# Cross-attention with the values as the stationary operand and two chunks of probabilities moving, and the gate weights loaded in two parts

### Which function is being tuned?

```python
h = rmsnorm(x, g_pre);  z = h @ w_in            # z split into u, v, ga, xb, gb, q, gc
out_a = chunk_spatial_gate(u, rmsnorm(v), w_s, b_s) * silu(ga)      # w_s: 4 heads, 128x128, lower triangle
xc = causal_conv(xb);  r = sigmoid(xc @ w_a + b_a);  i = sigmoid(xc @ w_x + b_x)   # block-diagonal w_a, w_x
out_b = rg_lru(xc, r, i) * silu(gb)
s = einsum('nthd,nshd->nhts', q, k) * 64 ** -0.5   # 4 heads of 64, 256 memory tokens
out_c = einsum('nhts,nshd->nthd', softmax(s), v_mem) * silu(gc)
y = x + rmsnorm(concat(out_a, out_b, out_c) @ w_out, g_post)
```

### Which lines change?

The values become the stationary operand. `v_z[mt]` holds for each head three blocks of 64 columns: for an even head zeros, hi, lo; for an odd one lo, hi, zeros. Two slices of 128 columns of it are the weights. The probabilities of two chunks, side by side, move: 256 columns. The product comes out already transposed. Even heads have their main part in PSUM partitions 0 to 63 and their corrections in 64 to 127, odd heads the other way round. So the result is not transposed any more; ScalarE copies the corrections across the halves (`corrections`, 2 instructions for a pair of chunks), and VectorE adds them and multiplies by the gate (`attended`, 3 instructions for a pair). As rows can't be scaled in that layout, the probabilities are divided by their sum before they are transposed (ScalarE, 4 instructions for a chunk, after VectorE's reciprocal). The transposes of the probabilities move behind `gemm` group 1, and the values stand behind group 2 of every second tile. `split_q` moves ahead of the copies of the transposed probabilities. VectorE's reciprocal moves ahead of its evacuation of group 0, the remainders of the probabilities behind that of group 1. GpSimd writes the zero blocks with four small instructions at the start. `ones` shares the memory of `fix`.

To make room, `gate_w` is split: `gate_w0` (two blocks, for `gates(0, g)`) is loaded where `gate_w` was; `gate_w12` (five blocks, 640 KB) and `wsT` share the memory of `pT_lo`, and are loaded once `gemm(12, 0)` is done, ahead of tile 14's weights on SP's queue. GpSimd masks `wsT` after `low_w(13)`, ahead of `times_rstd(0)`. The first transpose of v waits for the last `attended`; before, it was the second transpose that waited for the last L1131. VectorE's loop over tiles 5 and 6 is written out.

```diff
+        gate_w0 = sb("gate_w0", [P, 2, 2, P])
+        with nc.sbuf_tensor("gate_w12", [P, 2, len(GATE_PAIRS) - 2, P], F) as gate_w12, \
+             nc.sbuf_tensor("wsT", [P, AH, P], F) as wsT:
+            pass
+        pT_lo = sb("pT_lo", [P, 2048], R)
...
+        v_z = [over("v_z0", Z0 + 8 * TT + 2048, [P, NH, 3 * HD]), over("v_z1", XR0, [P, NH, 3 * HD])]
...
-            sp.dma_start(wsT[:, :, :], d["wsT"]).then_inc(wsT_in, 16)
-            sp.dma_start(gate_w[:, :, :, :], d["gate_w"]).then_inc(gatew_in, 16)
+            sp.dma_start(gate_w0[:, :, :, :], d["gate_w"][:, :, 0:2, :]).then_inc(gatew_in, 16)
...
             for m in (12, 13, 14, 15):
+                if m == 14:
+                    sp.wait_ge(z_done, 3 * 12 + 1)
+                    sp.dma_start(gate_w12[:, :, :, :], d["gate_w"][:, :, 2:, :]).then_inc(gatew_in, 16)
+                    sp.dma_start(wsT[:, :, :], d["wsT"]).then_inc(wsT_in, 16)
                 sp.wait_ge(wlo_done, m - 1)
                 load_w(m, m % 2)
...
+            def values():
+                for h in range(NH):
+                    even = h % 2 == 0
+                    main, low = (slice(HD, 3 * HD), slice(0, 2 * HD))[::1 if even else -1]
+                    out = ps[:, 6 + h // 2, (h % 2) * 256:(h % 2 + 1) * 256]
+                    for mt in range(MT):
+                        x = 2 * h + mt
+                        pe.matmul(out, v_z[mt][:, h, main], pT_hi[h // 2][:, x % 4, :],
+                                  start=(mt == 0), stop=False, skip_group_check=True)
+                        last = pe.matmul(out, v_z[mt][:, h, low], pT_lows[:, x, :],
+                                         start=False, stop=(mt == 1), skip_group_check=True)
+                last.then_inc(pv_done, 1)
...
                     gemm(m, 0, u)
+                    gemm(m, 1, u)
                     for b in range(2):
-                        pe.wait_ge(p_done, s * 4 + (2 + 2 * b))
+                        pe.wait_ge(pn_done, s * 4 + (2 + 2 * b))
...
                     gemm(m, 2, u)
-                    pe.wait_ge(attn_done, s + 1)
-                    for t in range(2):
-                        last = pe.transpose(ps[:, 7, t * P:(t + 1) * P],
-                                            attn[:, t * P:(t + 1) * P], ident[:, :])
-                    last.then_inc(attnT_done, 1)
+                    if u == 1:
+                        pe.wait_ge(pTlo_done, i * 4 + 4)
+                        values()
...
-                if c == 1:
-                    pe.wait_ge(c_done, 8)
+                if c == 0:
+                    pe.wait_ge(c_done, NPAIR)
...
+            def corrections(pair):
+                act.wait_ge(pv_done, pair + 1)
+                act.activation(fix[0:HD, :, :], ps[HD:P, 6:8, 0:256], ACT.Copy).then_inc(fix_done, 1)
+                act.activation(fix[HD:P, :, :], ps[0:HD, 6:8, 256:512], ACT.Copy).then_inc(fix_done, 1)
...
+                act.wait_ge(rsum_done, s + 1)
+                for h in range(NH):
+                    act.activation(probs[:, h * NM:(h + 1) * NM], probs[:, h * NM:(h + 1) * NM], ACT.Copy,
+                                   scale=rsum[:, h:h + 1]).then_inc(pn_done, 1)
+                if after is not None:
+                    split_q(after, 1 - u)
...
             split_tile(12)
-            attention(7)
+            attention(7, 1)
+            corrections(NPAIR - 1)
...
             low_w(13, 1)
+            pool.wait_ge(wsT_in, 16)
+            pool.affine_select(out=wsT[:, :, :], in_=wsT[:, :, :], compare_op=ALU.is_ge, fill=0.0, base=0,
+                               pattern=[[0, AH], [1, P]], channel_multiplier=-1).then_inc(w_masked, 1)
...
+            def attended(pair):
+                dve.wait_ge(fix_done, 2 * pair + 2)
+                own.mark(dve.tensor_tensor(fix[0:HD, :, :], ps[0:HD, 6:8, 0:256], fix[0:HD, :, :], ALU.add))
+                own.link(dve.tensor_tensor(fix[HD:P, :, :], ps[HD:P, 6:8, 256:512], fix[HD:P, :, :], ALU.add))
+                cols = mixT[:, 6:8, pair * 2 * P:(pair + 1) * 2 * P]
+                dve.tensor_tensor(cols, fix[:, :, :], cols, ALU.mult).then_inc(c_done, 1)
```

More of the change, by code:

```diff
@@ L103, in build @@
         rows = sb("rows", [P, AW + 8])
-        gate_w = sb("gate_w", [P, 2, len(GATE_PAIRS), P])
-        wsT = sb("wsT", [P, AH, P])
-        ident, ones = sb("ident", [P, P]), sb("ones", [P, P])
+        gate_w0 = sb("gate_w0", [P, 2, 2, P])
[3 more added lines that the diff above has]
+        pT_lo = sb("pT_lo", [P, 2048], R)
+        ident = sb("ident", [P, P])
         eps = sb("eps", [P, 1])
-        attn = sb("attn", [P, NM])
+        fix = sb("fix", [P, 2, 2 * P])
+        ones = fix[:, 0, 0:P]
         par = sb("par", [P, N_PAR])
@@ L454, in _, with gate_of @@
                         last.then_inc(pTp_done, 1)
[L455 to L466, removed]
-                    gemm(m, 2, u)
-                    pe.wait_ge(attn_done, s + 1)
-                    for t in range(2):
-                        last = pe.transpose(ps[:, 7, t * P:(t + 1) * P],
-                                            attn[:, t * P:(t + 1) * P], ident[:, :])
-                    last.then_inc(attnT_done, 1)
+                    gemm(m, 2, u)
+                    if u == 1:
+                        pe.wait_ge(pTlo_done, i * 4 + 4)
+                        values()
+            def gate_of(x):
+                return gate_w0 if x < 2 else gate_w12
             def gates(j, g):
+                if j == 1:
+                    pe.wait_ge(gatew_in, 32)
                 for gate in range(2):
@@ L484, in gates @@
                     x = GATE_PAIRS.index((j, j))
-                    last = pe.matmul(ps[:, bank, 0:GN], gate_w[:, gate, x, :], mixT[:, 3 + j, cols],
-                                     start=True, stop=True)
+                    last = pe.matmul(ps[:, bank, 0:GN], gate_of(x)[:, gate, x % 2 if x < 2 else x - 2, :],
+                                     mixT[:, 3 + j, cols], start=True, stop=True)
                     for x, kin in pairs:
@@ L489, in gates @@
                             r, c = (slice(96, 128), slice(0, 32)) if kin < j else (slice(0, 32), slice(96, 128))
-                            last = pe.matmul(ps[c, bank, 0:GN], gate_w[r, gate, x, c], mixT[r, 3 + kin, cols],
+                            last = pe.matmul(ps[c, bank, 0:GN], gate_of(x)[r, gate, x % 2 if x < 2 else x - 2, c], mixT[r, 3 + kin, cols],
                                              start=False, stop=True, skip_group_check=True)
@@ L711, in _ @@
             act.wait_ge(kv_done, 2)
-            act.activation(v_hl[:, :, :, 0:HD], kv[:, :, 256:512].rearrange("p m (h n) -> p m h n", h=NH),
-                           ACT.Copy).then_inc(vhi_done, 1)
+            act.wait_ge(const_set, 9)
+            for mt in range(MT):
+                act.activation(v_z[mt][:, :, HD:2 * HD], kv[:, mt, 256:512].rearrange("p (h n) -> p h n", h=NH),
+                               ACT.Copy).then_inc(vhi_done, 1)
             def split_q(c0, slot):
@@ L732, in _, with attention @@
                 act.activation(sig_c[j], mixT[:, 6 + j, :], ACT.Sigmoid).then_inc(gcsig_done, 1)
-            def attention(s):
+            def corrections(pair):
+                act.wait_ge(pv_done, pair + 1)
+                act.activation(fix[0:HD, :, :], ps[HD:P, 6:8, 0:256], ACT.Copy).then_inc(fix_done, 1)
+                act.activation(fix[HD:P, :, :], ps[0:HD, 6:8, 256:512], ACT.Copy).then_inc(fix_done, 1)
+            def attention(s, u, after=None):
                 for h in range(NH):
@@ L926, in _ @@
             pool.memset(ones[:, :], 1.0).then_inc(const_set, 1)
+            pool.wait_ge(const_set, 4)
+            for mt in range(MT):
+                z = v_z[mt][:, :, :].rearrange("p (t o) n -> p o t n", t=2)
+                for odd in range(2):
+                    pool.tensor_scalar(z[:, 1, :, 2 * HD:3 * HD] if odd else z[:, 0, :, 0:HD],
+                                       ones[:, :].rearrange("p (t n) -> p t n", t=2), 0.0, None,
+                                       ALU.mult).then_inc(const_set, 1)
             pool.memset(eps[:, :], EPS).then_inc(const_set, 1)
@@ L1073, in _ @@
                 dve.tensor_tensor(tile, tile, rstdB[:, :], ALU.mult).then_inc(q_done, 1)
-            dve.wait_ge(vhi_done, 1)
-            dve.tensor_tensor(v_hl[:, :, :, HD:2 * HD], kv[:, :, 256:512].rearrange("p m (h n) -> p m h n", h=NH),
-                              v_hl[:, :, :, 0:HD].bitcast(F), ALU.subtract).then_inc(vlo_done, 1)
+            dve.wait_ge(vhi_done, 2)
+            for mt in range(MT):
+                v = kv[:, mt, 256:512].rearrange("p (t o n) -> p o t n", t=2, o=2)
+                z = v_z[mt][:, :, :].rearrange("p (t o) n -> p o t n", t=2)
+                for odd in range(2):
+                    dve.tensor_tensor(z[:, odd, :, 0:HD] if odd else z[:, odd, :, 2 * HD:3 * HD], v[:, odd, :, :],
```

(17 more changed lines are left out.)

40 lines of the change are left out of this document (18 added, 22 removed).

### What does the profiler show before the change?

How to read it: one execution, slowest core, us unless ns; L and a number is a source line. 1 busy time by engine, 2 the same in 40 slices (tenths; PEclk the granted TensorE clock), 3 DMA queues, 4 the chain that set the end, 5 groups by cost and what they waited for, 6 DMA issues and landing times.

```text
span 428.6 us, 6191 instructions
## 1 busy us (share of the span) xinstructions
PE 413.7 (97%) x2452; PEld 369.8 (86%) x2452; DVE 222.5 (52%) x310; ACT 175.1 (41%) x286; POOL 124.6 (29%) x69
## 2 busy tenths in 40 slices
PE   1999999999999999999999999999999999999994
PEld 1999899999999999998699788967998678888883
DVE  3968787444488786533479724481557351111112
ACT  5954737243134214316592516265526332222211
POOL 0023743232232323204251403020420524434430
PEclk9999999999999999999999999999999999999998
DMA  7992030111013011101070500160244021222232
GB/s 284 384 409 91 2 99 2 50 49 48 1 49 98 5 49 50 32 16 50 0 245 4 197 2 7 45 243 2 98 121 140 2 99 50 89 78 81 94 102 98
DMA packets 12916, 38.18 MB, mean 89 GB/s; under 512 B 2096, under 2 KB 2488, under 8 KB 12768
## 3 DMA queue, kind: packets, MB, share of 16 engines
q1 hardware_dynamic: 12896, 37.91, 25.1%
HBM read 33.07 MB, written 4.83 MB: 88 GB/s over the span
## 4 chain that ended last, share of the span: by engine, by line
PE 89%; DVE 5%; ACT 2%; issue 2%; DMA 1%; SPq 0%; DVEq 0%; ACTq 0%
PE ps L363 47%; PE ps L626 21%; PE ps L419 3%; PE ps L490 3%; PE ps L485 3%; PE ps L461 2%; PE ps L452 2%; PE ps L538 2%; PE ps L560 1%; PE ps L463 1%; DMA mixT<-in_xT 1%; PE ps L639 1%; PE ps L637 1%; PE ps L510 1%; PE ps L445 1%
## 5 line engine op out<-in xcount | busy, mean ns | idle before, releaser
L363 PE MATMUL ps<-x_hi,w_hi 128*128 128x344 f32 x456 | 150.7, 330 | 8.6 <-DVE x_lo L1043 8.6
L363 PE MATMUL ps<-x_hi,w_lo 128*128 128x344 f32 x456 | 146.5, 321 | 0.0
L363 PE MATMUL ps<-x_lo,w_hi 128*128 128x344 f32 x456 | 146.3, 321 | 0.0
L363 PEld LDWEIGHTS ps<-x_hi,w_hi 128*128 128x128 f32 x456 | 86.6, 190 | 11.0 <-issue 10.8
L918 POOL TENSOR_TENSOR w_lo<-w_stage,w_hi 128x1024 fp32r<-128x1024 f32 x17 | 43.4, 2551 | 165.7 <-ACT w_hi L663 165.7
L363 PEld LDWEIGHTS ps<-x_lo,w_hi 128*128 128x128 f32 x456 | 86.5, 190 | 0.1
L363 PEld LDWEIGHTS ps<-x_hi,w_lo 128*128 128x128 f32 x456 | 86.4, 189 | 0.0
L626 PE MATMUL ps<-x_hi,w_hi 128*128 128x512 f32 x128 | 50.6, 395 | 0.0
L626 PE MATMUL ps<-x_hi,w_lo 128*128 128x512 f32 x128 | 50.5, 394 | 0.0
L626 PE MATMUL ps<-x_lo,w_hi 128*128 128x512 f32 x128 | 50.5, 394 | 0.0
L663 ACT ACTIVATE w_hi<-w_stage 128x1024 fp32r<-128x1024 f32 x18 | 19.0, 1056 | 69.1 <-PE ps L363 69.0
(11 more groups left out here) (189 smaller groups left out, 634.4 us busy)
## 6 DMA issues: line engine op xcount, KB each, us to landing
w_stage<-in_w_tiles SPq DMA_DIRECT2D x18, 512.0 KB, 3.4
mixT<-in_xT SPq DMA_DIRECT2D x8, 516.0 KB, 8.2
x_ring<-in_x_all SPq DMA_DIRECT2D x8, 512.0 KB, 4.1
o_y<-zT SPq DMA_DIRECT2D x7, 512.0 KB, 2.9
zT<-in_w_out SPq DMA_DIRECT2D x5, 512.0 KB, 4.6
zT<-in_w_mem SPq DMA_DIRECT2D x4, 512.0 KB, 12.9
zT<-in_kcT SPq DMA_DIRECT2D x8, 256.0 KB, 4.6
zT<-in_vc SPq DMA_DIRECT2D x8, 256.0 KB, 4.5
```

The lines of the kernel that those rows point to most:

```text
L363: last = pe.matmul(ps[:, bank, 0:GN], w[:, slot, wk], xx[:, k, cols], start=(x == 0 and n == 0), stop=(x == KT - 1 and n == 2))
```

### What were the times without the change?

| | |
|---|---|
| Time, median of 3 runs | 430.96 us (430.12 to 430.98) |
| Time of the profiled execution | 430.37 us |
| Its span | 428.6 us |
| TensorE busy | 413.7 us, 97% |
| VectorE, ScalarE, GpSimd busy | 222.5, 175.1, 124.6 us |
| Granted TensorE clock, mean | 0.997 of full |

### What happened to the run time?

Run time went down by 1.7%.

The changed kernel takes 422.91 us (422.65 to 423.29, 4 runs) where the kernel before took 430.71 (430.12 to 430.98, 4 runs): 0.983 of it, 95% interval 0.981 to 0.984. Predicted was 422.9 with a range of 421.0 to 424.8. The profiled execution took 423.05 us, with a span of 421.3 against 428.6.

The account below looks back on a forecast made before the run. TensorE, busy 413.7 of 428.6 us, was taken as the bound. Terms -8.0 - 0.95 + 1.45 = -7.5 us against the profiled 430.37 gave 422.9 us, with an 8-in-10 range of 421.0 to 424.8.

Parts of the forecast that it names:

- the product's term: Product with the values: a pair of chunks costs 1.97 us instead of 3.98, 8.0 us less over four pairs.
- tile 12's wait: Ahead of tile 12's v transposes: last attended multiplication stands still behind GpSimd's low_w(13), TensorE loses 1.45 us once.
- The first step: First attention step: transposes behind group 1 give exponentials and divisions more cover, so its wait goes, 0.95 us less.
- New waits inside the steps: Attention steps: remainders take about 2.0 us under 3.78 of cover, leaving 1.8; no cost, less closely bounded in tiles 7 and 9.
- the second rival: Tiles 7 to 10: late divisions or remainders, or GpSimd blocking convolutions, cost some 0.5 us in four steps: 424.9; chance 0.12.
- The first rival: Ahead of tile 12's v transposes: the multiplication gets in before GpSimd, so no stall: 421.4 us; chance 0.2.
- The moved loads: From tile 12: gate_w12 and wsT, loaded later, land at about V + 10 (V: last product's end); no cost, no gain.

Follow-up runs that it names:

- double product: Changed kernel with each pair's product computed twice in a row, the second overwriting the first: 430.39 us, 7.6 more than the changed kernel.
- the halves: Changed kernel with each product matmul cut into two of 128 columns: 429.19 us interleaved (attention sums wrong), 429.51 us with each sum finished before the next.
- the second profile: Changed kernel run again unaltered, as yardstick for the experiments: 422.79 us.
- early transposes: Changed kernel with the transposes of the probabilities back behind gemm group 0: 432.49 us, 9.7 more than the changed kernel.
- early product: Changed kernel with each pair's product ahead of gemm group 2 instead of behind it: 429.21 us, 6.4 more than the changed kernel.

### Why was the prediction right?

The mechanism and its three terms came out as forecast. That the time was met to a tenth is luck: the product's term was 0.5 too small and tile 12's wait 0.15, and 0.3 of start and 0.2 behind tile 12's wait, which the sum did not have, gave the rest back. I forecast 7.5 less than the profiled execution's 430.37; the profiled executions differ by 7.32, the medians by 7.80.

- *The product.* Predicted 1.97 a pair and 3.98 gone, 8.0 us in all; measured 1.89, and 30.30 - 28.18 = 2.12 a pair, 8.5. The price of a matmul was right (0.118 for 0.119). The 0.07 of transition that the old product had doesn't appear behind the new one. That the scores' price carries over to the product is shown by the double product (+7.6), and that halving the columns hardly makes a matmul cheaper by the halves (0.110). TensorE's busy time fell by 8.3 where I had 9.
- *The first step.* 0.95 predicted and gained: no wait there. ScalarE's four divisions take 1.71 in place of my bound of 2.0. They end at 77.8, 0.7 ahead of the transposes. In the later steps they end 5.5 to 5.9 behind the scores' start, where I had 6.5, under 8.5 of cover. That the move hides them is shown by putting the transposes back.
- *New waits inside the steps.* None appears in TensorE's waits, in tiles 7 and 9 either; the second rival is out. The remainders are ready 1.5 behind the transposes in all four pairs (at 94.00 in the first, behind 92.48), under 3.8 of group 2, so the margin was 2.3 where I had 1.8.
- *Tile 12's wait.* Predicted 1.45, measured 1.6, with the mechanism shown from three sides. I had `low_w(13)` start at V + 2.3 and the multiplication come up at V + 2.75; they did so at V + 2.4 and V + 2.7. It ended at V + 5.35 (I had V + 5.25), and the gemm at V + 3.8. The first rival, in which the multiplication gets in ahead, missed by 0.3 us.
- *The moved loads.* `wsT` was there at V + 8.8 (191.49; I had V + 10), the mask took 0.64, and no wait follows. Only read from the trace; no run moved the loads back.
- *The rest.* Ahead of the attention the changed kernel's profile is 0.3 later (tile 4's first group starts at 70.91). The same kernel starts it at 70.76 in the second profile, and in the experiments, which are equal up to there, it starts between 70.37 and 71.17. So this is what executions differ by. From tile 12's transposes to the end it takes 421.3 - 188.08 = 233.2 against 428.6 - 195.60 = 233.0, and these 0.2 are the slower transposes behind the wait (0.87 against 0.66). With them 7.85 - 0.3 - 0.2 = 7.35 is the 7.3 between the spans.

### What carries over to other kernels?

Where TensorE sets the time and a matmul moves 128 columns or fewer, look for a second batch that shares one of the operands, and make the shared one stationary, so that both batches move in one matmul: here 128 columns cost 0.110 us and 256 cost 0.118. The work that this hands to other engines is free only as long as its place in their order leaves cover in front of TensorE's next use, and it pays to work out that cover step by step, with the collisions of VectorE and GpSimd in it. Where one such collision is left, exchanging two instructions on a third engine may remove it: the split of tile 13's weights ahead of the last corrections gives 420.82 us, 0.977 of the kernel before (0.976 to 0.979), the fastest version here.

### What did the runs show of the hardware that I had not expected?

A wait of TensorE can cost more than its length. Six transposes behind a wait of 1.6 us took 0.87 in place of 0.66, at a granted clock of 1.00. With 2.3 us of waiting in the first step of the kernel with early transposes the granted clock then stood at 0.50 for the window from 78 to 80 us, under full load, and the next 48 matmuls took 8.41 us in place of 7.55. Behind the 1.6 us waits of the changed kernel and of the one with the early product the windows read 1.00.
